# The second layer's first modulation vectors: from TensorE row products to GpSimd products and ScalarE sums

## What was changed

The stage `mod` keeps the first layer's 16 tiles alone; the squares and their sum move to its earlier blocks. The 16 chunks of the second layer become rows of the transposed weights. Beside `even_in`, GpSimd loads these rows, multiplies each chunk with the two conditions (32 products of 128x1024), and ScalarE sums each product along its rows with a copy that accumulates. ScalarE takes the sums at fixed steps of its loop over weight parts; GpSimd also issues the loads for VectorE's dot products between its own products. VectorE adds the bias at the end of the stage, and the second layer's scales are made one product stage later. The helper `rows_of` finds the row block of a chunk in the reordered array.

```diff
@@ -49,7 +49,7 @@
...
-    plan = [("mod", 32, "w"), ("even_in", 16, "w"), ("uq", 2, "w"), ("ukv", 1, "w"), ("even_out", 8, "w")]
+    plan = [("mod", EARLY, "w"), ("even_in", 16, "w"), ("uq", 2, "w"), ("ukv", 1, "w"), ("even_out", 8, "w")]
     plan += route(0)
@@ -264,7 +264,7 @@
...
              evacuated_out=None, banks=4, side=None, finish=None, stats=None, stats_after=1,
-             stats_first=0, follow=None, owe=True, normed=None, beside=None):
+             stats_first=0, follow=None, owe=True, normed=None, pooled=None, beside=None):
@@ -283,6 +283,8 @@
...
             normed.open(S)
+        if pooled is not None:
+            pooled.open(S)
         beside_done = S.sem("beside_done")
@@ -346,7 +348,10 @@
...
             def _(pool):
-                side.load(pool)
+                if pooled is not None:
+                    pooled.gpsimd(pool, side)
+                else:
+                    side.load(pool)
@@ -385,6 +390,8 @@
...
                         follow.scalar(act, c)
+                if pooled is not None:
+                    pooled.scalar(act, part - parts[0] + 1, len(parts))
             if follow is not None:
@@ -423,6 +430,8 @@
...
                 side.bias(dve)
+            if pooled is not None:
+                pooled.bias(dve)
             if finish is not None:
@@ -940,6 +949,68 @@
...
+def rows_of(rows, layer, c):
+    at = (CHUNKS - EARLY + c if layer else c - EARLY) * P
+    return rows[at:at + P, :]
+
+
+class PooledRows:
+
+
+    def __init__(self, rows, layer, chunks, c_rows, modulation, cols):
+        self.rows, self.layer, self.chunks, self.c_rows = rows, layer, chunks, c_rows
+        self.modulation, self.cols = modulation, cols
+        self.total = 2 * len(chunks)
+
+    def open(self, S):
+        self.ring = S.sb("pooled_ring", [P, SIDE, D])
+        self.prod = S.sb("pooled_prod", [P, 2, D])
+        self.arrived = [S.sem("pooled_arrived%d" % i) for i in range(SIDE)]
+        self.multiplied, self.summed = S.sem("pooled_multiplied"), S.sem("pooled_summed")
+        self.at = 0
+
+    def load(self, pool, i):
+        if i >= SIDE:
+            pool.wait_ge(self.multiplied, 2 * (i - SIDE + 1))
+        pool.dma_start(self.ring[:, i % SIDE, :], rows_of(self.rows, self.layer, self.chunks[i])
+                       ).then_inc(self.arrived[i % SIDE], 16)
+
+    def gpsimd(self, pool, side):
+        side_at = 0
+        for i in range(SIDE - 1):
+            self.load(pool, i)
+        for n in range(self.total):
+            i, s = divmod(n, 2)
+            if s == 0:
+                if i + SIDE - 1 < len(self.chunks):
+                    self.load(pool, i + SIDE - 1)
+                pool.wait_ge(self.arrived[i % SIDE], 16 * (i // SIDE + 1))
+            if n >= 2:
+                pool.wait_ge(self.summed, n - 1)
+            pool.tensor_tensor(self.prod[:, n % 2, :], self.ring[:, i % SIDE, :], self.c_rows[:, s, :],
+                               ALU.mult).then_inc(self.multiplied, 1)
+            while side_at < len(side.chunks) and n >= 3.7 * (side_at - 2):
+                side.load_one(pool, side_at)
+                side_at += 1
+        assert side_at == len(side.chunks)
+
+    def scalar(self, act, step, steps):
+        while self.at < self.total * (step - 4) // (steps - 4):
+            n = self.at
+            i, s = divmod(n, 2)
+            act.wait_ge(self.multiplied, n + 1)
+            act.activation(self.prod[:, n % 2, :], self.prod[:, n % 2, :], ACT.Copy,
+                           accum_out=self.modulation[:, self.layer, self.chunks[i], s:s + 1]).then_inc(self.summed, 1)
+            self.at += 1
+
+    def bias(self, dve):
+        lo, hi = self.chunks[0], self.chunks[-1] + 1
+        at = col_at("b_mod") + CHUNKS * self.layer
+        dve.wait_ge(self.summed, self.total)
+        dve.tensor_tensor(self.modulation[:, self.layer, lo:hi, :], self.modulation[:, self.layer, lo:hi, :],
+                          self.cols[:, at + lo:at + hi].unsqueeze(2).to_broadcast([P, hi - lo, 2]), ALU.add)
+
+
 class ModulationRows:
@@ -955,12 +1026,15 @@
...
+    def load_one(self, pool, i):
+        if i >= SIDE:
+            pool.wait_ge(self.done, self.streams * (i - SIDE + 1))
+        pool.dma_start(self.ring[:, i % SIDE, :], rows_of(self.rows, self.layer, self.chunks[i])
+                       ).then_inc(self.arrived[i % SIDE], 16)
+
     def load(self, pool):
-        for i, c in enumerate(self.chunks):
-            if i >= SIDE:
-                pool.wait_ge(self.done, self.streams * (i - SIDE + 1))
-            at = (self.layer * (CHUNKS - EARLY) + c - EARLY) * P
-            pool.dma_start(self.ring[:, i % SIDE, :], self.rows[at:at + P, :]).then_inc(self.arrived[i % SIDE], 16)
+        for i in range(len(self.chunks)):
+            self.load_one(pool, i)
@@ -3055,7 +3129,8 @@
...
                              evacuated_out=done, normed=normed, follow=latents,
-                             side=ModulationRows(mod_rows, 0, range(EARLY, 26), c_rows, 2, modulation, cols))
+                             side=ModulationRows(mod_rows, 0, range(EARLY, 26), c_rows, 2, modulation, cols),
+                             pooled=PooledRows(mod_rows, 1, range(EARLY), c_rows, modulation, cols))
@@ -3113,6 +3188,7 @@
...
             modulation_scales(dve, modulation, scales, cols, 0, 1, 2)
+            modulation_scales(dve, modulation, scales, cols, 1, 0, 2)
@@ -3442,7 +3518,7 @@
...
     first = W.take("mod")
-    blocks = 8
+    blocks = EARLY // 4
     with stage(nc, "mod") as S:
@@ -3451,7 +3527,7 @@
...
         acc = S.ps("acc", [P, 2, 512])
-        turned = S.ps("turned", [P, 2 * 2 * EARLY])
+        turned = S.ps("turned", [P, 2 * EARLY])
         loaded, silu_done, ordered, h_loaded, c_split, row_out, turned_done, zeroed = (
@@ -3469,7 +3545,7 @@
...
             W.prime(sync)
-            W.feed(sync, first, 32)
+            W.feed(sync, first, EARLY)
             sync.wait_ge(line_out, 1)
@@ -3495,17 +3571,17 @@
...
                         W.next_hi(act, 2 * first + KD * b + k)
-                    if b in (4, 5) and k in (3, 7):
-                        if b == 4 and k == 3:
+                    if b in (2, 3) and k in (3, 7):
+                        if b == 2 and k == 3:
                             act.wait_ge(h_loaded, 16)
-                        two = slice(4 * (b - 4) + k // 4 * 2, 4 * (b - 4) + k // 4 * 2 + 2)
+                        two = slice(4 * (b - 2) + k // 4 * 2, 4 * (b - 2) + k // 4 * 2 + 2)
                         act.activation(sq[:, two, :], h[:, two, :], ACT.Square).then_inc(squared, 1)
...
                 act.activation(row[:, b % 2, :], acc[0:2, b % 2, :], ACT.Copy).then_inc(row_out, 1)
-                if b == 5:
+                if b == 3:
                     act.wait_ge(lined, 1)
@@ -3536,7 +3612,7 @@
...
                     turn(b - 1)
-                if b == 4:
+                if b == 2:
                     pe.wait_ge(table_in, 48)
@@ -3553,25 +3629,22 @@
...
                 W.write_lo(dve, g)
-            for part in range(2 * 32):
+            for part in range(2 * EARLY):
                 if 2 * first + part != kept:
                     W.next_lo(dve, 2 * first + part)
-                if part in (43, 47, 51):
-                    n = (part - 43) // 4
+                if part in (24, 28, 31):
+                    n = (24, 28, 31).index(part)
                     dve.wait_ge(squared, n + 2)
...
                     dve.tensor_tensor(sq[:, 0:2, :], sq[:, 0:2, :], sq[:, 2 * n + 2:2 * n + 4, :], ALU.add).then_inc(added, 1)
-                if part == 55:
-                    dve.wait_ge(added, 3)
-                    dve.tensor_tensor(sums[:, :], sq[:, 0, :], sq[:, 1, :], ALU.add)
+            dve.wait_ge(added, 3)
+            dve.tensor_tensor(sums[:, :], sq[:, 0, :], sq[:, 1, :], ALU.add)
             dve.wait_ge(turned_done, blocks)
             at = col_at("b_mod")
-            chain(dve.tensor_tensor(modulation[:, :, 0:EARLY, :], turned[:, :].rearrange("p (l c s) -> p l c s", l=2, s=2),
-                                    cols[:, at:at + 2 * CHUNKS].rearrange("p (l c) -> p l c", l=2)[:, :, 0:EARLY].unsqueeze(3)
-                                    .to_broadcast([P, 2, EARLY, 2]), ALU.add))
-            for layer in range(2):
-                modulation_scales(dve, modulation, scales, cols, layer, 0, 2)
+            chain(dve.tensor_tensor(modulation[:, 0, 0:EARLY, :], turned[:, :].rearrange("p (c s) -> p c s", s=2),
+                                    cols[:, at:at + EARLY].unsqueeze(2).to_broadcast([P, EARLY, 2]), ALU.add))
+            modulation_scales(dve, modulation, scales, cols, 0, 0, 2)
             at_f, at_in = col_at("norm_f"), col_at("norm_in")
@@ -4132,7 +4205,7 @@
...
     f = {}
-    f["mod"] = np.concatenate([row_tiles(a["w_mod"][i][:, :EARLY * P]) for i in range(2)])
+    f["mod"] = row_tiles(a["w_mod"][0][:, :EARLY * P])
     w = a["even_w_in"][0]
@@ -4272,7 +4345,7 @@
...
```

(2 more changed lines are left out.)

## The computation

```python
for i in range(DEPTH):                      # DEPTH = 2
    mod_l = [m[:, None, :] for m in jnp.split(jax.nn.silu(c) @ w_mod[i] + b_mod[i], 6, axis=-1)]
    mod_c = jnp.split(jax.nn.silu(c_ctx) @ w_mod[i] + b_mod[i], 6, axis=-1)
    nl = modulate(rmsnorm(hl, norm1_g[i]), mod_l[0], mod_l[1])     # h * (1 + scale) + shift
    nc = modulate(rmsnorm(hc, norm1_g[i]), mod_c[0], mod_c[1])
    ...
```

## Where the time went without the edit

| | us |
|---|---|
| time, median of 3 runs (4330.64 to 4338.26) | 4330.86 |
| span of the profiled execution | 4337.4 |
| TensorE busy in it | 4013.5 (93%) |
| VectorE busy | 3247.1 (75%) |
| ScalarE busy | 2036.0 (47%) |
| GpSimd busy | 1183.1 (27%) |

### Its profile

How to read it: one execution, slowest core, us unless ns; L and a number is a source line. 1 busy time by engine, 2 the same in 40 slices (tenths; PEclk the granted TensorE clock), 3 DMA queues, 4 the chain that set the end, 5 groups by cost and what they waited for, 6 DMA issues and landing times. The chain is left out here.

```text
span 4337.4 us, 73960 instructions
## 1 busy us (share of the span) xinstructions
PE 4013.5 (93%) x28196; PEld 3844.5 (89%) x28196; DVE 3247.1 (75%) x5783; ACT 2036.0 (47%) x3498; POOL 1183.1 (27%) x1024
## 2 busy tenths in 40 slices
PE   7888988989899998979999999999999989999898
PEld 4666988989899997769999999899888989989897
DVE  6886898778688887677987788766567676656766
ACT  5253334767433333345444444444564454457444
POOL 0010002667588884110169455100000000000000
PEclk9999999999999998989999999999999999999999
DMA  6333445988899995536866788664324545432453
GB/s 249 106 136 107 145 155 183 329 325 299 303 331 334 330 329 201 177 132 197 269 226 212 266 295 298 207 206 162 117 98 163 186 154 186 162 135 87 160 186 122
DMA packets 281749, 896.08 MB, mean 207 GB/s; under 512 B 29697, under 2 KB 73569, under 8 KB 278967
## 3 DMA queue, kind: packets, MB, share of 16 engines
q1 hardware_dynamic: 223342, 673.66, 45.4%
q0 software_dynamic: 55520, 201.60, 13.6%
q10 hardware_dynamic: 2536, 16.10, 0.9%
HBM read 834.86 MB, written 56.14 MB: 205 GB/s over the span
## 5 line engine op out<-in xcount | busy, mean ns | idle before, releaser
L156 DVE TENSOR_TENSOR weight_lo<-weight_ring,weight_hi 128x1024 fp32r<-128x1024 f32 x1084 | 1362.6, 1258 | 648.6 <-ACT weight_hi L151 633.6
L151 ACT ACTIVATE weight_hi<-weight_ring 128x1024 fp32r<-128x1024 f32 x1084 | 1141.8, 1054 | 1178.7 <-issue 692.2
L188 PE MATMUL pair0e_acc<-pair_xh,weight_hi 128*128 128x384 f32 (+1 forms) x1152 | 408.8, 355 | 19.1 <-DVE pair_xl L574 8.8
L188 PE MATMUL pair0e_acc<-pair_xl,weight_hi 128*128 128x384 f32 (+1 forms) x1152 | 398.1, 346 | 0.0
L188 PE MATMUL pair0e_acc<-pair_xh,weight_lo 128*128 128x384 f32 (+1 forms) x1152 | 397.6, 345 | 0.0
L188 PE MATMUL pair0e_acc<-pair0e_coef_hi,weight_hi 128*128 128x384 f32 x1024 | 343.7, 336 | 13.3 <-DVE pair0e_coef_lo L2643 13.3
L188 PE MATMUL pair0e_acc<-pair0e_coef_lo,weight_hi 128*128 128x384 f32 x1024 | 343.2, 335 | 0.0
L188 PE MATMUL pair0e_acc<-pair0e_coef_hi,weight_lo 128*128 128x384 f32 x1024 | 343.2, 335 | 0.0
L188 PE MATMUL peer10e_dot<-peer_xh,weight_hi 128*128 128x224 f32 (+1 forms) x1152 | 326.1, 283 | 12.9 <-DVE weight_lo L156 6.1
L188 PE MATMUL peer10e_dot<-peer_xl,weight_hi 128*128 128x224 f32 (+1 forms) x1152 | 318.5, 276 | 0.0
L188 PE MATMUL peer10e_dot<-peer_xh,weight_lo 128*128 128x224 f32 (+1 forms) x1152 | 318.4, 276 | 0.0
(11 more groups left out here) (646 smaller groups left out, 12310.9 us busy)
## 6 DMA issues: line engine op xcount, KB each, us to landing
weight_ring<-in_w_tiles SPq DMA_DIRECT2D x572, 512.0 KB
weight_ring<-in_peer_tiles SPq DMA_DIRECT2D x512, 512.0 KB
pair_acts<-pair0e_gelu SPq DMA_DIRECT2D x64, 384.0 KB
pair0e_act_in<-pair_acts SPq DMA_DIRECT2D x64, 384.0 KB
peer_acts<-peer10e_gelu SPq DMA_DIRECT2D x64, 224.0 KB
peer10e_act_in<-peer_acts SPq DMA_DIRECT2D x64, 224.0 KB
pair_coefs<-pair0e_G ACTq DMA_DIRECT2D x12, 1024.0 KB, 14.0
pair0e_kept_in<-pair_coefs SPq DMA_DIRECT2D x64, 192.0 KB
```

What stands on the lines that cost most here:

```text
L151: act.activation(self.tile_of(self.hi, g), self.ring[:, g % RING, :], ACT.Copy).then_inc(self.hi_done, 2)
L156: dve.tensor_tensor(self.tile_of(self.lo, g), self.ring[:, g % RING, :], self.tile_of(self.hi, g).bitcast(F32), ALU.subtract).then_inc(sel ...
L188: last = pe.matmul(out, lhsT, rhs, start=start and i == 0, stop=stop and i == len(passes) - 1, **more)
```

## Forecast, written ahead of the run

The prediction took the modulation stage as waiting for weights and the input product as bound by TensorE. Minus 28 us saved plus 45 us of turns gave plus 17, taken as plus 15: 4346 us, range 4314 to 4362.

## On the chip

Slower: a run takes 0.56% more time than it did.

The changed kernel is slower. Its median is 4362.83 us (4351.98 to 4370.03, 6 runs) against 4333.51 us (4330.64 to 4340.86, 6 runs) before. The medians differ by 29.3 us; the ratio is put at 1.0056 with a 95% interval of 1.0044 to 1.0068, about 24 us.

A forecast was written before the change was run, and what follows sets the result against it.

The forecast's parts named there:

- The saving of 16 weight tiles in the modulation stage: Modulation stage, waiting for weights: dropping 16 of 32 tiles saves about 30 us, counted as 28 us.
- The length of a product of 1024 columns: GpSimd beside the input product: one 128x1024 product, undisturbed, takes about 2.4 us, judged from 192 and 256 columns.
- The engines take turns: Input product: GpSimd's products and VectorE's two-input operations run one after the other, 72 and 49 us making 121 us.
- How large: Input product: taking turns needs 121 us instead of 76, 45 us more; some turns fall into VectorE's gaps.
- The way to the end: Input product: products and load issues are some 8 us too many; ScalarE waits before writing weights; stage ends with GpSimd.
- The other side: Input product: GpSimd and VectorE hardly disturb each other, only 8 to 11 us are added, about 4313 us; faster 0.25.
- The time: Whole kernel: 4346 us, range 4314 to 4362, plus 15 us; slower 0.55, within 0.2% 0.2, faster 0.25.

## Looking back

### Why the prediction was right in direction, and where its steps missed

The main cause of the slowdown is that VectorE's operations on two tensors in SBUF, the memory that the engines share, stand still while GpSimd multiplies. 32 products of about 2.4 us beside the input product raised VectorE's busy time in that stage from 90.8 to 150.2 us and the stage from 110.1 to 162.9 us, 52.8 us more than before, against 27.6 us saved in the modulation stage. With the products running and nothing waiting for them the stage took 163.1 us (time ratio 1.0054); with all waits and sums but products of 64 columns it took 112.1 us (ratio 0.9942); with no products at all 110.2 us (ratio 0.9944). The full change has 1.0056.

- **The saving of 16 weight tiles in the modulation stage (said: 28 us).** Right: 27.6 us in the changed kernel, 28.2 us when the products, their loads and the sums were left out.
- **The length of a product of 1024 columns (said: about 2.4 us).** Right: shortest 2.335 us, median 2.456 us.
- **The engines take turns (said: products and VectorE's two-input operations come one after the other).** Right, and the runs show it. A remainder of the weights (`weight_lo`) of 1.22 us took 3.40 us beside a product, a dot product 3.37 us; reciprocals stayed at 3.34 us and copies from TensorE's accumulator at 0.69 us. The Trainium skill, page "SBUF — State Buffer", section "Who interferes with whom", states this as a lock: a VectorE instruction with two inputs in SBUF contends with a GpSimd instruction that reads SBUF, and whoever comes first holds the shared ports for its whole instruction. The trace agrees on the blocking: 3.40 us is 2.2 us above 1.22 us, nearly a whole product of 2.40 us. On who comes first it does not agree in every row: with nobody waiting for a product, a `weight_lo` whose record starts 0.38 us before a product waited for it and four more.
- **How large (said: 45 us, cut to about 43 for gaps of VectorE).** This term was mis-sized; the stage became 52.8 us longer. VectorE waited 59.4 us where 45 were said, and its gaps took up 6.6 us where 2 were said (59.4 less 6.6 is the 52.8 us). The count named the remainders of the weights, the dot products and the convolution. It did not name the scaling of the tokens at the start of the stage, where two early products cost 5.5 us (7.6 to 13.1 us), nor the remainders of the latents (`q_lo` and `kv_lo`, together 2.0 to 8.4 us). One operation with a single tensor input waited too, the scalar multiplication that starts `even_y`: 484 ns before and 1534 ns on average after, 4.2 us. The same section of the Trainium skill counts `tensor_scalar` among the operations that can enter a mode with both ports; the trace agrees: the two that ran beside a product took 2.61 and 2.55 us, the other two 0.49 and 0.48 us. Which of these groups made the forecast too small is not shown: with nobody waiting for a product the latents' remainders met none (0.69 us each), and the stage was as long.
- **The way to the end (said: GpSimd's products and load issues do not fit, ScalarE holds the weights back, the stage ends with GpSimd).** This step missed. In the changed kernel GpSimd's last product ended at 203.2 us, 10.3 us before the stage, whose last work is VectorE's. With no one waiting for a product GpSimd was done 23 us before the end of the stage, and the kernel was as slow. The delay goes straight through VectorE: its remainders of the weights come late, and TensorE waited 26.0 us for them, where it waited for none before; behind its last product TensorE then stood idle for 19.6 us instead of 5.1 us until VectorE had finished. The rest is about 5 us of longer waits for the tokens' remainders (`even_xl`) and 7.0 us in which TensorE was busy longer, at a granted clock of 0.80 instead of 0.93. In the full change ScalarE did wait 38.5 us for products, but taking the waits away won nothing. Whether the products and load issues would fit beside an undelayed stage (said: 8 us too many, though 72 and 11 us against 76 us make 7) stays open.
- **The other side (said: about 4313 us if the engines hardly disturb each other).** No run had full products that disturb nobody. The run with products of 64 columns, which keeps the loads, waits and sums, comes near: 4309.53 us.
- **The time (said: 4346 us, range 4314 to 4362).** The ratio of 1.0056 on 4333.5 us is about 4358 us, inside the range; the median of all runs, 4362.83 us, lies just above its upper end. The forecast of plus 15 us was too small by the undersized term. That the number came this near although the way to the end was wrong is in part luck: the sum was made for a stage that ends with GpSimd, and the wait that counts was VectorE's.

### What to carry to other kernels

GpSimd's idle time is no free room for elementwise products while VectorE is busy for most of a stage, above all with operations that read two tensors from SBUF. Here a product of about 2.4 us cost VectorE 1.9 us on average (59.4 us over 32 products). Before such work is moved, add the GpSimd time to VectorE's busy time in that stage, not to GpSimd's own: 75 us of products (32 times the shortest, 2.335 us) and 90.8 us make 166 us, where the stage had 110.1 us; it took 162.9 us. What a chain of waits between engines costs can be told from what the work itself costs with two runs: the work with nobody waiting, and all the waits with tiny work.

### What the runs showed of the hardware that was not expected

- Most of the waiting was VectorE's. GpSimd's products took 2.645 us on average against 2.335 us at best, about 10 us over all 32, with single ones up to 3.395 us. VectorE was held for 59.4 us; its dot products went from 1.214 to 2.305 us on average.
- How long a waiting VectorE operation is held varies. With nobody waiting for a product, one `weight_lo` of 1.22 us took 13.06 us through five products that ran one behind the other. In the changed kernel another five ran without a recorded pause, and there a VectorE operation got in behind each product: `weight_lo` took 2.79 us, the two `q_lo` behind it 5.61 us together. What decides between the two is not shown.

```profile
188.90 14.34 POOL L990 TENSOR_TENSOR even_in_pooled_prod<-even_in_pooled_ring,c_rows_sb 128x1024 f32<-128x1024 f32 x5
...
189.96 2.79 DVE L156 TENSOR_TENSOR weight_lo<-weight_ring,weight_hi 128x1024 fp32r<-128x1024 f32 x1
...
192.67 5.61 DVE L763 TENSOR_TENSOR even_q_lo<-even_in_latent_sq,even_q_hi 128x512 fp32r<-128x512 f32 x2
```

- ScalarE's copies that sum along a row (1.05 us, and 0.19 us to read the sum) ran 32 times beside its other work for 1.9 us of stage, in the run with products of 64 columns.
